# Experts' rows added by the scattering DMA to rows that hold the residual

### What is the reference?

```python
def _hier_moe(h, w_gr, b_gr, w_er, b_er, w_gate, w_up, w_down):
    ...
    out = jnp.zeros((N, D), jnp.float32)
    for e in range(N_EXPERTS):
        he = jax.nn.silu(t @ w_gate[e]) * (t @ w_up[e])
        out = out + gates[:, e:e + 1] * (he @ w_down[e]).astype(jnp.float32)
    return out.astype(h.dtype).reshape(B, S, D)

# in reference(), after the attention y:
        x = _layer_norm(DN_ALPHA * x + (1.0 + g1) * y, ln_g[i, 0], ln_b[i, 0])
        h = x * (1.0 + sc2) + sh2
        y = _hier_moe(h, ...)
        x = _layer_norm(DN_ALPHA * x + (1.0 + g2) * y, ln_g[i, 1], ln_b[i, 1])
```

### What does the change do?

`y_rows` (2048 rows) is replaced by `sum_rows` (1024 rows). Each tile of `xa` is stored there from SyncE's queue, partly between the stores of `h2_rows`, partly among the first loads of the experts' weights; GpSimd waits for these stores before its first gather. The scatter becomes an indirect DMA that adds (`compute_op=ALU.add`), to the token's row. Since a token's two rows can be in neighbouring tiles, a scatter is issued only when the one before it has landed; before, that wait stood behind the issue. At the end one row for each token is loaded, and TensorE's sums, GpSimd's adds and VectorE's add of `xa` are gone.

```diff
--- before.py
+++ after.py
@@ -59,7 +59,7 @@
                 w_gr, b_gr, w_er, b_er, w_gate, w_up, w_down, out):
     inv_freq = (1.0 / np.float32(10000.0) ** (np.arange(0, ROPE, 2, dtype=np.float32) / np.float32(ROPE))).astype(np.float32)
     h2_rows = nc.dram_tensor("h2_rows", [S, D], F32, kind="Internal").ap()
-    y_rows = nc.dram_tensor("y_rows", [TOPK * S, D], F32, kind="Internal").ap()
+    sum_rows = nc.dram_tensor("sum_rows", [S, D], F32, kind="Internal").ap()
 
     ctx = ExitStack()
     with ctx:
@@ -258,7 +258,6 @@
         slot_dv = sb("slot_dv", [P, TOPK, T])
         idx_f = sb("idx_f", [P, LOOP_TABLE])
         idx_u = sb("idx_u", [P, LOOP_TABLE], U32)
-        dst_u = sb("dst_u", [P, LOOP_TABLE], U32)
         idx_now = [sb(f"idx_now{i}", [P, 1], U32) for i in range(2)]
         dst_now = [sb(f"dst_now{i}", [P, 1], U32) for i in range(2)]
         te_col = sb("te_col", [P, 1])
@@ -377,8 +376,7 @@
         y_stored = [sem(f"y_stored{i}") for i in range(2)]
         y_all = sem("y_all")
         ld_y = [sem(f"ld_y{i}") for i in range(T)]
-        added = sem("added")
-        summed = sem("summed")
+        xa_stored = sem("xa_stored")
         out_done = sem("out_done")
         last_out = sem("last_out")
         stored = sem("stored")
@@ -455,6 +453,10 @@
             sp.wait_ge(proj_done, H * PROJ)
             sp.dma_start(Ga, ln_g[0, 0:1, :].broadcast_to([P, D])).then_inc(ld_ln, 16)
             sp.dma_start(Ba, ln_b[0, 0:1, :].broadcast_to([P, D])).then_inc(ld_ln, 16)
+            def store_xa(t):
+                sp.wait_ge(xa_done, t + 1)
+                sp.dma_start(sum_rows[t * P:(t + 1) * P, :], xa[:, t, :]).then_inc(xa_stored, 16)
+
             for t in range(T):
                 if t == 0:
                     sp.wait_ge(o_done, H * T)
@@ -464,6 +466,8 @@
                 if t >= 1:
                     sp.wait_ge(h2_done, t)
                     sp.dma_start(h2_rows[(t - 1) * P:t * P, :], h2[(t - 1) % 2]).then_inc(h2_stored[(t - 1) % 2], 16)
+                if t >= 3:
+                    store_xa(t - 3)
 
             def load_gate_up(e):
                 slot = gu_ring[:, (e % SLOTS) * GU:(e % SLOTS + 1) * GU].rearrange("p (g k n) -> p g k n", g=2, k=KD)
@@ -481,6 +485,8 @@
             sp.dma_start(h2_rows[(T - 1) * P:, :], h2[(T - 1) % 2]).then_inc(h2_stored[(T - 1) % 2], 16)
             load_gate_up(1)
             load_down(0)
+            for t in range(T - 3, T):
+                store_xa(t)
             load_gate_up(2)
             load_down(1)
             for e in range(SLOTS):
@@ -515,8 +521,7 @@
             sp.wait_ge(y_all, 1)
 
             for t in range(T):
-                for a, dst in ((0, ya), (1, yb)):
-                    sp.dma_start(dst[t], y_rows[a * S + t * P:a * S + (t + 1) * P, :]).then_inc(ld_y[t], 16)
+                sp.dma_start(ya[t], sum_rows[t * P:(t + 1) * P, :]).then_inc(ld_y[t], 16)
             for t in range(T):
                 if t < T - 2:
                     sp.wait_ge(out_done, t + 1)
@@ -868,17 +873,6 @@
             down(rounds, 1)
 
 
-            pe.wait_ge(xa_done, T)
-            pe.wait_ge(y_all, 1)
-            for t in range(0, T, 2):
-                for n, term in enumerate((xa[:, t, :], ya[t], yb[t])):
-                    if n == 1:
-                        pe.wait_ge(ld_y[t], 32)
-                    for half in range(2):
-                        ins = mm(PS[:, t + half, :], ident[:], term[:, half * 512:(half + 1) * 512], n == 0, n == 2)
-                ins.then_inc(summed, 1)
-
-
         @block.scalar
         def _(act):
             act.wait_ge(ld_c, 16)
@@ -1410,7 +1404,6 @@
             then(dve_.tensor_copy(idx_f[:, 0:TILES_MAX], PS[:, 2, 0:TILES_MAX]))
             then(dve_.tensor_scalar(pad[:], idx_f[:], 0.0, 4.0 * S, ALU.is_equal, ALU.mult))
             then(dve_.scalar_tensor_tensor(out=row_f[:], in0=idx_f[:], scalar=-1.0, in1=pad[:], op0=ALU.add, op1=ALU.add))
-            then(dve_.tensor_copy(dst_u[:], row_f[:]))
             then(dve_.tensor_scalar(past[:], row_f[:], float(S) - 0.5, -float(S), ALU.is_gt, ALU.mult))
             then(dve_.tensor_tensor(row_f[:], row_f[:], past[:], ALU.add))
             dve_.tensor_copy(idx_u[:], row_f[:]).then_inc(table_done, 1)
@@ -1483,13 +1476,8 @@
 
 
             def residual(t):
-                if t % 2 == 0:
-                    dve.wait_ge(summed, t // 2 + 1)
-                    r = PS[:, t:t + 2, :].rearrange("p a n -> p (a n)")
-                else:
-                    dve.wait_ge(added, t // 2 + 1)
-                    r = ya[t]
-                    then(dve_.tensor_tensor(r, r, xa[:, t, :], ALU.add))
+                dve.wait_ge(ld_y[t], 16)
+                r = ya[t]
                 dve_.bn_stats(bn[:, 0, :], r[:, 0:512])
                 then(dve_.bn_stats(bn[:, 1, :], r[:, 512:D]))
                 dve_.bn_aggr(mv[:, T + t, :], bn[:].rearrange("p a b -> p (a b)")).then_inc(std_in, 1)
@@ -1606,19 +1594,20 @@
                 if ahead:
                     pool.wait_ge(xgT_done, n + 3)
                     g_.tensor_copy(idx_now[b][:], idx_u[:, bass.ds(n + 4, 1)])
-                g_.tensor_copy(dst_now[b][:], dst_u[:, bass.ds(n, 1)]).then_inc(idx_set, 1)
+                g_.tensor_copy(dst_now[b][:], idx_u[:, bass.ds(n, 1)]).then_inc(idx_set, 1)
                 pool.wait_ge(idx_set, n + 3)
                 if ahead:
                     pool.sem_inc(idx_seen, 1)
                     gather(b)
-                pool.wait_ge(ye_out, n + 2)
-                pool.sem_inc(idx_seen, 1)
-                g_.indirect_dma_start(y_rows, bass.IndirectOffsetOnAxis(dst_now[b][:, 0:1], 0), y_e[b], None,
-                                      bounds_check=TOPK * S - 1, oob_is_err=False).then_inc(y_stored[b], 16)
                 if not (isinstance(i, int) and n == 0):
                     pool.wait_ge(y_stored[1 - b], i * 16 + (16 if c >= 1 else 0))
                     pool.sem_inc(y_free, 1)
-
+                pool.wait_ge(ye_out, n + 2)
+                pool.sem_inc(idx_seen, 1)
+                g_.indirect_dma_start(sum_rows, bass.IndirectOffsetOnAxis(dst_now[b][:, 0:1], 0), y_e[b], None,
+                                      bounds_check=S - 1, oob_is_err=False, compute_op=ALU.add).then_inc(y_stored[b], 16)
+
+            pool.wait_ge(xa_stored, 16 * T)
             pool.sem_inc(y_free, 2)
             g_.tensor_copy(idx_now[0][:], idx_u[:, 0:1])
             g_.tensor_copy(idx_now[1][:], idx_u[:, 1:2]).then_inc(idx_set, 1)
@@ -1650,11 +1639,8 @@
                 g_.tensor_tensor(yb[t], ya[t], lnb2, ALU.add).then_inc(out_done, 1)
 
             pool.wait_ge(ld_ln2, 32)
-            for t in range(1, T, 2):
-                pool.wait_ge(ld_y[t], 32)
-                g_.tensor_tensor(ya[t], ya[t], yb[t], ALU.add).then_inc(added, 1)
-                for u in range(max(0, t - 3), t - 1):
-                    add_bias(u)
+            for t in range(T - 2):
+                add_bias(t)
 
 
 def proj_bank(h, m):
```

### Where does the old version spend its time?

One profiled execution on the slowest core, in us unless ns is written; L12 is line 12 of the kernel. 1 busy time (PEld: TensorE's weight loads), 2 busy tenths in 40 slices (PEclk: granted clock), 3 DMA queues, 4 the chain that ended last, 5 costly groups with the idle time before them and its releaser, 6 DMA issues.

```text
span 1188.2 us, 19114 instructions
## 1 busy us (share of the span) xinstructions
PE 1084.0 (91%) x6094; PEld 868.2 (73%) x6095; DVE 783.6 (66%) x1307; ACT 444.2 (37%) x762; POOL 284.3 (24%) x271
## 2 busy tenths in 40 slices
PE   0999799999999999999999993799999999999961
PEld 0755699999999999998788882767777777777620
DVE  8287356565666666666647778367777777777648
ACT  0432533333333333343411111345555555555402
POOL 1000211111111111111513331223333333333227
PEclk9999899999999999999999995589999999999986
DMA  9976300000000000000012217369988995698564
GB/s 351 346 256 260 109 9 8 7 7 7 7 7 7 7 7 7 7 7 28 9 64 78 72 63 292 132 229 343 340 311 338 337 346 210 255 329 329 197 251 187
DMA packets 62037, 182.72 MB, mean 154 GB/s; under 512 B 33586, under 2 KB 33586, under 8 KB 46386
## 3 DMA queue, kind: packets, MB, share of 16 engines
q1 hardware_dynamic: 51348, 165.50, 37.7%
q0 software_dynamic: 10656, 16.80, 4.0%
HBM read 177.02 MB, written 27.26 MB: 172 GB/s over the span
## 4 chain that ended last, share of the span: by engine, by line
PE 87%; DVE 9%; issue 1%; ACT 1%; DMA 1%; DVEq 0%; SPq 0%; POOLq 0%; ACTq 0%
PE banks L532 75%; PE banks L661 5%; PE banks L823 3%; DVE reg_mod L1103 2%; PE banks L630 1%; PE banks L840 1%; PE banks L542 1%; DVE reg_x L1497 1%; PE banks L763 1%; PE banks L689 1%; DMA reg_mod<-in_b_mod_dram 1%; DVE reg_up L1492 0%; DVE bn L1493 0%; PE banks L574 0%; DVE bn L1494 0%
## 5 line engine op out<-in xcount | busy, mean ns | idle before, releaser
L1438 DVE TENSOR_TENSOR wgu_lo<-gu_ring,wgu_hi 128x2048 fp32r<-128x2048 f32 x72 | 164.6, 2287 | 97.5 <-ACT wgu_hi L1042 95.7
L1042 ACT ACTIVATE wgu_hi<-gu_ring 128x2048 fp32r x72 | 137.7, 1914 | 159.3 <-PE banks L532 135.2
L532 PE MATMUL banks<-reg_work 128*128 128x64 f32 (+1 forms) x1216 | 158.4, 278 | 8.6 <-DVE reg_work L1403 7.5
L946 ACT ACTIVATE reg_work<-banks,neg_max 128x128 f32<-128x128 f32 (+7 forms) x128 | 94.9, 742 | 178.0 <-DVE neg_max L1168 169.4
L532 PEld LDWEIGHTS banks<-reg_work 128*128 128x128 f32 x1216 | 152.3, 199 | 12.0 <-DVE reg_work L1403 8.0
L1178 DVE COPY reg_work<-banks 128x512 f32<-128x512 f32 (+1 forms) x192 | 100.0, 547 | 53.1 <-PE banks L661 52.9
L532 PE MATMUL banks<-reg_x,reg_work 128*128 x288 | 129.6, 593 | 1.7 <-DVE reg_work L1449 1.7
L532 PE MATMUL banks<-wgu_hi,xgT_hi 128*128 128x512 f32 x288 | 117.9, 409 | 4.6 <-DVE xgT_lo L1428 4.6
L1168 DVE TENSOR_REDUCE neg_max<-banks 128x1 f32<-128x128 f32 (+7 forms) x128 | 96.9, 757 | 35.0 <-PE banks L532 32.6
L532 PE MATMUL banks<-wgu_hi,xgT_lo 128*128 128x512 f32 x288 | 114.4, 397 | 0.0
L532 PE MATMUL banks<-wgu_lo,xgT_hi 128*128 128x512 f32 x288 | 113.7, 395 | 0.0
(11 more groups left out here) (275 smaller groups left out, 2023.7 us busy)
## 6 DMA issues: line engine op xcount, KB each, us to landing
gu_ring<-in_w_gate_dram SPq DMA_DIRECT2D x32, 1024.0 KB, 6.4
gu_ring<-in_w_up_dram SPq DMA_DIRECT2D x32, 1024.0 KB, 9.2
reg_x<-in_w_down_dram SPq DMA_DIRECT2D x32, 1024.0 KB, 9.7
reg_up<-in_w_mod_dram SPq DMA_DIRECT2D x16, 1024.0 KB, 6.8
reg_x<-in_x_dram SPq DMA_DIRECT2D x2, 2048.0 KB, 14.0
reg_klo<-in_w_mod_dram SPq DMA_DIRECT2D x4, 1024.0 KB, 6.9
reg_work<-in_w_mod_dram SPq DMA_DIRECT2D x4, 1024.0 KB, 6.9
reg_x<-in_w_o_dram SPq DMA_DIRECT2D x1, 4096.0 KB, 17.5
```

Source lines behind the costliest of these rows:

```text
L532: return nc.tensor.matmul(o, a, b, start=start, stop=stop, skip_group_check=True)
L946: nc.scalar.activation(probs[i % 2][:, 0:w], PS[:, b:b + 2, :].rearrange("p a n -> p (a n)")[:, at0:at0 + w], ACT.Exp, bias=neg_max[:, i:i ...
L1042: nc.scalar.activation(wgu_hi[half][:], raw[:, :, half * 4:half * 4 + 4, :], ACT.Copy).then_inc(gu_hi, 1)
L1438: dve_.tensor_tensor(wgu_lo[half][:], raw[:, :, half * 4:half * 4 + 4, :], wgu_hi[half][:].bitcast(F32), ALU.subtract).then_inc(gu_lo, 1)
```

### How long did it take before?

| | us |
|---|---|
| median of 3 runs | 1189.64 (1188.88 to 1190.3) |
| the profiled execution | 1189.89 |
| its span | 1188.2 |
| PE busy | 1084.0 (91%) |
| DVE busy | 783.6 (66%) |
| ACT busy | 444.2 (37%) |
| POOL busy | 284.3 (24%) |

### What was expected?

TensorE was taken to bound the experts' loop (10.04 us a tile), VectorE the end. Minus 9.5 us (VectorE), minus 5 (earlier start), plus 3 (last landing) made about minus 11; with 1 us of stalls, 1180 us, range 1174 to 1225.

### Did it help?

Run time went up by 1.1%.

| | before, us | after, us |
|---|---|---|
| median | 1189.58 (4 runs, 1188.88 to 1190.3) | 1201.79 (4 runs, 1199.5 to 1206.88) |
| the profiled execution | 1189.89 | 1206.88 |
| its span | 1188.2 | 1205.1 |

The changed kernel is slower by 1.1%: ratio 1.0109, 95% interval 1.0074 to 1.0143. Its four runs also lie further apart (7.4 us) than those of before (1.4 us); the profiled one is the slowest of them, so its trace shows 17 us where the medians show 12.

What follows compares the result with a forecast made beforehand.

Steps and rivals of the forecast that it cites:

- a scatter lands within 9.5 us, so that the loop loses 1 us in all: Experts' loop: adding scatters mostly land inside 9.5 us, within TensorE's 10.04 us period, with a few stalls worth 1 us.
- this very chain, landing plus 1 us: Experts' loop: with 12 us landings the period becomes landing plus 1 us, giving about 1284 us; chance of slower overall 0.35.
- a landing of 10.5 us at 1215 us: Experts' loop, milder slow case: adding scatters landing in 10.5 us would give a kernel time of 1215 us.
- the 57 real rows a tile: Experts' loop: about 57 real rows a tile (2048 over 36) were to keep the adding scatter's landing mostly inside 9.5 us.
- VectorE needs 3.1 us a tile at the end, 25 us for eight, so that 9.5 us go: Kernel's end: VectorE keeps only statistics and scaling, 25 us for eight tiles against 34.5 us before, minus 9.5 us.
- the last landing doubles: After the loop: the adding scatter also reads its rows, so its last landing takes twice 3.23 us, plus 3 us.
- the first statistics start 5 us earlier: Kernel's end: without TensorE's 3.71 us of summing and half of the first loads, statistics start earlier, minus 5 us.
- the stores of the residual are free: Before the loop: the extra 4 MB of stores fall where transfers have idle time, before 750 us.

### Why was the prediction wrong?

The forecast was 1180 us: at the end 9.5 us less of VectorE's work and 5 us from an earlier start, against 3 us for a longer last landing and 1 us of stalls in the loop. Measured were 1201.79 us, against 1189.58 before.

**The main cause.** A scatter that adds keeps the transfer engines busy for longer than one that writes the same rows, and the loop had no room for it beside the weights. With the adding replaced by plain writes and all else of the change kept, the kernel took 1183.46 us instead of 1201.79: 18.3 us. With the adding kept and the weights cut from 3 to 2.1 MB an expert it took 1184.07 us. The queue that carries gathers and scatters needed 75 us of all 16 transfer engines instead of 48 us for the same 16.8 MB, in a loop of 350 us of which the stretch from 830 to 930 us was 88% full before.

**How it reached TensorE: two waits, not one.** The delay became time where an engine waits for a landing before it issues the next transfer: such a chain runs at landing plus issue. GpSimd had this by the change, as each scatter waits for the one before: landings of 10.4 us at the median (up to 1128 us of the span), at most 13.5, plus 1 us, against a tile of 10.04 us. SyncE had it already, waiting for one expert's gate and up weights before loading the next; where the scatters' wait was lifted (adds into two tables, taken in turn), the chain of waits held their landings, 10.6 and 10.8 us, plus 1.1 us each. With the scatters' wait lifted alone the kernel took 1197.51 us, with the loads' wait lifted alone 1202.58, with both lifted 1189.19, 5.7 us above the kernel with plain scatters, of which 3 are the last landing. The order of the scatters is then an amplifier: with plain scatters it cost 2.8 us of the loop, with adding ones, once the loads no longer wait for each other, 13.4 us (1202.58 against 1189.19).

**The step that a scatter lands within 9.5 us, so that the loop loses 1 us in all, failed.** The prediction had the figures: 8.2 us at the median, 10.3 at most, a period of 10.04, engines 88% busy. It named this very chain, landing plus 1 us, as the way to lose, and the measured landing was 10.4 us. It put a landing of 10.5 us at 1215 us, which is a slip: by its own formula 36 tiles x 1.46 us, less the 11 us gained, give 1231. The kernel stayed below either, as the landings were not all that long: the last three took 4.6 to 6.2 us, and from the first scatter's start (788.3 us) to the last one's (1155.0 us) a period was 10.5 us on average. The error was to take the 57 real rows a tile as an argument: the 8.2 us of before were measured with those same 57 rows. Nor did it see the second chain, SyncE's, which the trace of before showed as 155.7 us of waiting for the weights of the expert ahead. From first scatter to last landing the time rose by 25.4 us in the traces, where 4 were forecast (1 of stalls, 3 for the last landing).

**The step that VectorE needs 3.1 us a tile at the end, 25 us for eight, so that 9.5 us go, failed too.** From first statistics to the end of the last scaling it was 34.6 us before and 34.6 us after. The add of the residual was gone, but the scaling took 3.28 us instead of 1.28 in six of eight tiles: it reads two operands from SBUF and stood still until GpSimd's bias add (2.34 us), issued 0.14 us ahead of it, had ended. VectorE's reciprocal releases ScalarE's scaling, this releases GpSimd's add, and that meets the next scaling of VectorE, so each tile renews the collision. Before, half the tiles were scaled out of PSUM and took 1.28 us. With GpSimd's adds taken out, the scaling was 1.28 us in all tiles, the end 12.0 us shorter and the kernel at 1190.09 us, 11.7 us less. The prediction put this scaling at 1.28 to 1.70 us; the chain of before has one that took 3.07 us:

```profile
1153.33 3.07 DVE reg_x L1497
```

The Trainium skill, page "SBUF — State Buffer", section "Who interferes with whom", says that a VectorE instruction with two SBUF inputs contends with a GpSimd instruction that reads SBUF, that the port pair they share is an exclusive lock, and that the order of issue decides who is blocked. The traces agree: 3.28 us when issued 0.14 us behind the add, 1.28 us without it.

**Right: the last landing doubles.** 3.23 us became 6.05, put at plus 3. With scatters that write it took 3.21 us at the same place.
The Trainium skill, page "Collectives: The Full Stack", section "The bandwidth ceiling: the fold count and why AG ≠ RS ≠ AR", says of ReduceScatter, a collective that adds, that the add needs two source reads, with two read descriptors on the same ring, so that it runs at about half the rate of AllGather, which copies. The last landings are in line with such a factor (6.05 / 3.21 = 1.9). That the scatter is slow for this reason isn't shown: the profile lists 10656 packets for this queue with the add and without it, and 172.82 MB read from HBM in both.

**Right: the first statistics start 5 us earlier** (5.2 us, without TensorE's sums and with half of the loads), **and the stores of the residual are free**: the first scatter was issued at 788.3 us of the span, not later than before (791.5 us). That small difference is no gain to claim: in the six experiments, all of which store the residual too, it lay between 787.4 and 792.1 us.

### What carries over to other kernels?

Where an engine waits for a transfer to land before it issues the next, compare landing plus issue with the period of the stage, at the loaded landing and not the idle one; at 8.2 us in 10.04, with transfers 88% busy, little room was left for a longer landing, and every such chain on every queue has to be looked at, also those that the change doesn't touch. Moving sums into the DMA saved compute instructions and was paid in transfer time: beside this weight stream the add cost 18.3 us, and with the weights cut to 2.1 MB an expert the kernel with the add was back at 1184.07 us. An operation removed from VectorE is only worth its time if the remaining ones don't meet GpSimd instead: look which of them read two SBUF tensors and what starts together with them.

### What did the runs show of the hardware?

- An adding scatter of the same bytes landed in 6.05 us against 3.21 us for a writing one with idle queues, and in 10.2 against 9.0 us at the median of all 36, most of them beside the weights. GpSimd's instruction that issues it took 1.60 us instead of 1.01.
- The packets and bytes that the profile lists did not change with the add (10656 packets, 16.8 MB), nor did the MB read from HBM (172.82 with the add and without it, in the same order), only the packets' time did: 6.2% against 4.0% of the span. The cost of an add does not show in the bytes.
- VectorE's scaling with two SBUF operands waited out GpSimd's whole 2.34 us add and then took about its usual length: 3.28 us against 1.28.
